# Values of the compressed attention branch: four heads in two rounded products, with the operands split and spread on VectorE and ScalarE

## The diff under test

The compressed values are kept as a high and a low rounded part instead of one 32-bit copy for each head. The hidden rows that they come from are written eight times over by ScalarE with a broadcast read, so that the product leaves the values in each block of 16 partitions. For each group ScalarE spreads them, one operation for each head in steps 0 to 3: it multiplies with a column that is one in the 16 partitions of that head (for the high and for the low part of the probabilities) and zero elsewhere. In steps 4 and 5 VectorE waits for the exponentials, rounds the probabilities and subtracts to get their low part, both laid side by side, in the same step as their maxima; the transposition turns high and low part together. ScalarE then copies the turned block in one operation, and two products of 512 columns, with the values' high part and with their low part, give all four heads. Two fills with zeros and three copies of the values on VectorE go, and a small fill comes.

```diff
--- before.py
+++ after.py
@@ -44,7 +44,7 @@
 LN_EPS, NORM_EPS = 1e-5, 1e-6
 LAM_INIT = 0.8 - 0.6 * math.exp(-0.3 * 0)
 PARAM_DMAS = 7
-GROUP_STEPS, QUARTER_STEPS = 62, 8
+GROUP_STEPS, QUARTER_STEPS = 64, 8
 
 
 U_AIN, U_GLU, U_AOUT, U_KV, U_NSA = 0, 4, 5, 7, 14
@@ -102,7 +102,7 @@
 _CONST = {}
 _at = 0
 for _name, _width in [("ident", P), ("steps", 16), ("causal", 3 * P), ("strict", P), ("later", P), ("ones", P),
-                      ("cos", TOK), ("sin", TOK), ("cmp_bias", NT * 16), ("cmp_valid", NT * 16)]:
+                      ("cos", TOK), ("sin", TOK), ("cmp_bias", NT * 16), ("cmp_valid", NT * 16), ("own_head", 4)]:
     _CONST[_name] = (_at, _width)
     _at += _width
 CONST_W = _at
@@ -138,6 +138,7 @@
     valid = (n * CSTRIDE + CBLOCK - 1 <= t) & (n < NCMP)
     put("cmp_valid", valid.astype(np.float32))
     put("cmp_bias", np.where(valid, 0.0, NEG).astype(np.float32))
+    put("own_head", (row % 64 // 16 == np.arange(4)[None, :]).astype(np.float32))
     put("steps", np.broadcast_to(PH * np.concatenate([np.arange(8), 8 * np.arange(8)]).astype(np.float32), (P, 16)))
     return c
 
@@ -250,29 +251,31 @@
     KW = kv("k_win_cols", [P, KVH, TOK])
     VS = kv("v_slc_rows", [P, NT, COLS])
     VW = kv("v_win_rows", [P, NT, COLS])
-    VC = kv("v_cmp_rows", [P, KVH, HD])
-    kv_end = (157 + 16) * K1 + 256 + 2048
+    VHL = kv("v_cmp_high_low", [P, 2, KVH, HD], F32R)
+    kv_end = (157 + 16) * K1 + 256 + 4096
     comp = region(kv_end, END)
 
     KVS = comp("kv_sums", [P, 10, COLS])
     KVC = at("kv_cmp", [P, 2, 2, CSTRIDE, TOK // CSTRIDE, 2, KVH], F32R, base + 112 * K1)
     GB = comp("gain_bias_half", [P, 2, DM // 2])
-    HS = comp("cmp_rows", [P, 2, P])
     HC = comp("cmp_hidden", [P, 2, 16, KVH])
     W2 = comp("cmp_w2", [P, 2, HD])
+    HCR = at("cmp_hidden_rows", [P, KVH, 8, 16], F32, placed["kv_sums"] + 12 * K1)
+    VBD = at("cmp_values_by_head", [P, 4, 2, HD], F32R, base + 124 * K1)
     nsa = region(kv_end, END)
     OB = nsa("branch_out", [P, 3, NT, COLS])
     ZB = nsa("z_tmp", [P, NT, COLS])
     QT = nsa("q_cols", [P, 4, TOK])
     PB_ = nsa("probs", [P, 2, 384])
     PTB = nsa("probs_cols", [P, 2, 384])
-    CP = nsa("cmp_probs", [P, 2, 4, 32])
+    CP = nsa("cmp_probs", [P, 2, 4, 16])
+    CHL = nsa("cmp_probs_high_low", [P, 2, 2, 64], F32R)
     GATE = nsa("gates", [P, NT, GATES])
     NM = nsa("neg_max", [P, 2, 8])
     RS = nsa("row_sum", [P, 2, 8])
     OS = nsa("out_scale", [P, 2, 8])
     YB = OB[:, 0, :, :]
-    PTC = nsa("cmp_probs_cols", [P, 2, 4, P])
+    PTC = nsa("cmp_probs_cols", [P, 2, P], F32R)
     GT = at("gate_cols", [P, TOK], F32, placed["probs"])
     GW = at("gate_w", [P, KT, GATES], F32, base + kv_end)
     GWS = at("gate_w_high_low", [P, KT, 2, 64], F32R, base + kv_end + 3 * K1)
@@ -352,6 +355,7 @@
     kv_added, kv_high, comp_turned = sem("kv_added"), sem("kv_high"), sem("comp_turned")
     comp_full, comp_act, comp_dve = sem("comp_full"), sem("comp_act"), sem("comp_dve")
 
+    hidden_zeroed, cmp_split, by_head = sem("hidden_zeroed"), sem("cmp_split"), sem("by_head")
     gate_split, gate_full, gate_tanh = sem("gate_split"), sem("gate_full"), sem("gate_tanh")
     gate_sum = sem("gate_sum")
     gw_in = sem("gw_in")
@@ -938,8 +942,9 @@
         pe.wait_ge(comp_act, 4)
         nc.tensor.matmul(BK[0][:, 0:NCMP * KVH], W2[:, 0, :], HC[:, 0, 0:NCMP, :].rearrange("p n h -> p (n h)"),
                          start=True, stop=True)
+        pe.wait_ge(hidden_zeroed, 1)
         for h in range(KVH):
-            ins_ = nc.tensor.matmul(BK[1][0:NCMP, h * HD:(h + 1) * HD], HC[:, 1, 0:NCMP, h], W2[:, 1, :],
+            ins_ = nc.tensor.matmul(BK[1][:, h * HD:(h + 1) * HD], HCR[:, h, :, :].rearrange("p r n -> p (r n)"), W2[:, 1, :],
                                     start=True, stop=True)
         ins_.then_inc(comp_full, 1)
 
@@ -989,12 +994,13 @@
                 ins_.then_inc(s_full, 1)
 
             def turn(n):
-                pe.wait_ge(p_ready, g * 10 + (n + 1))
                 if n:
                     pe.wait_ge(pt_ready, g * 10 + n)
                 if n in (4, 5):
-                    ins_ = nc.tensor.transpose(BK[2][:, 0:P], CP[:, n - 4, :, :].rearrange("p h n -> p (h n)"), ID)
+                    pe.wait_ge(cmp_split, g * 2 + (n - 3))
+                    ins_ = nc.tensor.transpose(BK[2][:, 0:P], CHL[:, n - 4, :, :].rearrange("p c n -> p (c n)").bitcast(F32), ID)
                 else:
+                    pe.wait_ge(p_ready, g * 10 + (n + 1))
                     for b in range(3):
                         ins_ = nc.tensor.transpose(BK[2][:, b * P:(b + 1) * P], PB_[:, n % 2, b * P:(b + 1) * P], ID)
                 ins_.then_inc(t_full, 1)
@@ -1004,9 +1010,10 @@
                 if n:
                     pe.wait_ge(o_read, g * 10 + n)
                 if n in (4, 5):
-                    for h in range(4):
-                        ins_ = nc.tensor.matmul(BK[3][:, h * P:(h + 1) * P], PTC[:, n - 4, h, :],
-                                                VC[:, g:g + 1, :].rearrange("p o d -> p (o d)"), start=True, stop=True)
+                    pe.wait_ge(by_head, 4 * (g + 1))
+                    for part_ in range(2):
+                        ins_ = nc.tensor.matmul(BK[3][:, :].rearrange("p (h d) -> p h d", h=4), PTC[:, n - 4, :], VBD[:, :, part_, :],
+                                                start=part_ == 0, stop=part_ == 1)
                 else:
                     v = VS if n < 4 else VW
                     for b, (t, k) in enumerate(((0, 0), (1, 0), (1, 1))):
@@ -1568,9 +1575,10 @@
             if s != 2:
                 return
             act.wait_ge(comp_turned, 1)
-            for i in range(2):
-                nc.scalar.activation(HC[:, i, 0:NCMP, :].rearrange("p n h -> p (n h)"), BK[2][:, 64 * i:64 * i + NCMP * KVH],
-                                     ACT.Gelu_apprx_tanh).then_inc(comp_act, 1)
+            nc.scalar.activation(HC[:, 0, 0:NCMP, :].rearrange("p n h -> p (n h)"), BK[2][:, 0:NCMP * KVH],
+                                 ACT.Gelu_apprx_tanh).then_inc(comp_act, 1)
+            copies = BK[2][:, 64:64 + NCMP * KVH].rearrange("p (n h) -> p h n", h=KVH).unsqueeze(2).to_broadcast([P, KVH, 8, NCMP])
+            nc.scalar.activation(HCR[:, :, :, 0:NCMP], copies, ACT.Gelu_apprx_tanh).then_inc(comp_act, 1)
 
         unit()
         unit(first=lambda: (half_copy(U_KV + 5, G_KV + 4, flat(KW[:, 0:2, :])), comp_rows()), extras=comp_hidden)
@@ -1608,12 +1616,14 @@
                 if n >= 2:
                     act.wait_ge(o_full, g * 10 + (n - 1))
                 if n in (4, 5):
-                    for h in range(4):
-                        own = slice(32 * h, 32 * h + 32)
-                        ins_ = nc.scalar.activation(PTC[own, n - 4, h, :], BK[2][own, 0:P], ACT.Copy)
-                    ins_.then_inc(pt_ready, 1)
+                    nc.scalar.activation(PTC[:, n - 4, :], BK[2][:, 0:P], ACT.Copy).then_inc(pt_ready, 1)
                 else:
                     nc.scalar.activation(PTB[:, n % 2, :], BK[2][:, 0:384], ACT.Copy).then_inc(pt_ready, 1)
+
+            def values_by_head(h):
+                act.wait_ge(comp_dve, 3)
+                nc.scalar.activation(VBD[:, h, :, :], VHL[:, :, bass.ds(g, 1), :].rearrange("p c o d -> p c (o d)"), ACT.Copy,
+                                     scale=const("own_head")[:, h:h + 1]).then_inc(by_head, 1)
 
             def z_tanh_(j):
                 act.wait_ge(slot_used, g * 32 + SLOTS * (U_NSA + 2 + j))
@@ -1629,6 +1639,8 @@
                         turned_probs(i - 1)
                     if i < 10:
                         probs(i)
+                    if i < 4:
+                        values_by_head(i)
                     if i == 12:
                         z_tanh_(0)
                     if i == 29:
@@ -2380,7 +2392,8 @@
         def gate_parts(s):
             if s == 0:
                 steps.inc(V.memset(KC[:, :, NCMP:16], 0.0))
-                steps.inc(V.memset(VC[:, :, :], 0.0))
+                steps.inc(V.memset(f32(VHL[64:P, 1, :, :]), 0.0))
+                V.memset(HCR[:, :, :, NCMP:16], 0.0).then_inc(hidden_zeroed, 1)
             if s == 4:
                 v.wait_ge(natural_done, 1)
                 v.wait_ge(gw_in, 16)
@@ -2393,12 +2406,9 @@
                 steps.wait()
                 v.wait_ge(comp_full, 1)
                 steps.inc(V.tensor_copy(KC[:, :, 0:NCMP], BK[0][:, 0:NCMP * KVH].rearrange("p (n h) -> p h n", h=KVH)))
-                for r in range(4):
-                    ins_ = V.tensor_copy(VC[32 * r:32 * r + NCMP, :, :].rearrange("p h d -> p (h d)"), BK[1][0:NCMP, :])
-                    if r == 3:
-                        ins_.then_inc(comp_dve, 1)
-                    else:
-                        steps.inc(ins_)
+                steps.link(V.tensor_copy(VHL[:, 0, :, :].rearrange("p h d -> p (h d)"), BK[1][:, :]))
+                V.tensor_tensor(VHL[0:64, 1, :, :].rearrange("p h d -> p (h d)"), BK[1][0:64, :],
```

(9 more changed lines are left out.)

## The program it belongs to

```python
def nsa_attention(q, k_cmp, v_cmp, k_slc, v_slc, k_win, v_win):
    ...
        s = jnp.einsum('bqghd,bngd->bghqn', qb, k_cmp).astype(f32)
        p_cmp = masked_softmax(s, cmp_end[None, :] <= t[:, None])
        o_cmp = jnp.einsum('bghqn,bngd->bqghd', p_cmp.astype(dtype), v_cmp)
    ...
        s = jnp.einsum('bqghd,bgqkd->bghqk', qb, ks).astype(f32)
        p = masked_softmax(s, valid)
        o_slc = jnp.einsum('bghqk,bgqkd->bqghd', p.astype(dtype), vs)
    ...
        o_win = jnp.einsum('bghqk,bkgd->bqghd', p.astype(dtype), vw)
        return o_cmp, o_slc, o_win

def nsa_mixer(x, w_in, w_out, shared):
    ...
    proj = x @ w_in
    ...
    o = jnp.stack(nsa_attention(q, *shared), axis=2)
    y = jnp.sum(gate[..., None] * o * jax.nn.silu(z), axis=2).reshape(bsz, seq, ATTN_WIDTH)
    return y @ w_out
```

## Where the time went without the edit

| | |
|---|---|
| median of 3 runs | 2002.69 us (2002.27 to 2003.2) |
| time of the profiled execution | 2003.04 us |
| its span in the trace | 2001.2 us |
| TensorE busy | 99% of the span |
| granted TensorE clock | 0.999 |

### Its profile

The page is one execution under the profiler, slowest core; times in us unless marked ns, Lnnn a source line. Parts: engine busy times, 40 slices in busy tenths (PEclk is TensorE's granted clock), DMA queues, the critical chain, the costliest instruction groups (busy, mean ns, idle before and its releaser), DMA issues.

```text
span 2001.2 us, 31101 instructions
## 1 busy us (share of the span) xinstructions
PE 1989.1 (99%) x11977; PEld 1728.7 (86%) x11977; DVE 1314.0 (66%) x1926; ACT 977.3 (49%) x1439; POOL 72.8 (4%) x84
## 2 busy tenths in 40 slices
PE   9999999999999999999999999999999999999998
PEld 8998889988888888888999988888888888888887
DVE  6998877566666666578767756555555545555555
ACT  5654555354545454455456456544344434434443
POOL 2000122000000000100000001000000000000000
PEclk9999999999999999999999999999999999999999
DMA  9337568546464645756555555566666666666663
GB/s 293 96 133 264 167 202 260 160 136 187 126 194 129 188 144 167 247 154 197 166 168 155 155 168 190 177 188 191 197 189 189 191 192 189 189 197 181 195 192 107
DMA packets 203220, 360.75 MB, mean 180 GB/s; under 512 B 25392, under 2 KB 33936, under 8 KB 202448
## 3 DMA queue, kind: packets, MB, share of 16 engines
q1 hardware_dynamic: 200944, 351.82, 57.1%
q0 software_dynamic: 1664, 5.97, 0.9%
q10 hardware_dynamic: 480, 1.10, 0.1%
HBM read 355.96 MB, written 2.10 MB: 179 GB/s over the span
## 4 chain that ended last, share of the span: by engine, by line
PE 87%; DVE 7%; issue 1%; ACT 1%; POOL 0%; POOLq 0%; DVEq 0%; ACTq 0%
PE acc L533 36%; PE acc L537 9%; PE banks L567 9%; PE acc L567 9%; PE banks L533 8%; PE banks L570 4%; PE acc L570 4%; DVE w_high_low L1864 2%; PE banks L1013 1%; PE banks L986 1%; PE acc L585 1%; PE acc L607 1%; PE banks L999 1%; PE banks L1065 1%; PE banks L1089 0%
## 5 line engine op out<-in xcount | busy, mean ns | idle before, releaser
L1864 DVE TENSOR_TENSOR w_high_low<-raw,w_high_low 128x1024 fp32r<-128x1024 f32 x646 | 791.1, 1233 | 598.9 <-ACT w_high_low L1232 596.3
L1232 ACT ACTIVATE w_high_low<-raw 128x1024 fp32r<-128x1024 f32 x646 | 680.1, 1059 | 710.5 <-PE acc L533 293.4
L533 PE MATMUL acc<-w_high_low,x_high_low 128*128 128x512 f32 x1608 | 387.2, 396 | 0.4 <-DVE w_high_low L1864 0.4
L533 PEld LDWEIGHTS acc<-w_high_low,x_high_low 128*128 128x128 f32 x1608 | 299.4, 188 | 63.2 <-issue 0.8
L533 PE MATMUL acc<-w_high_low,h_high 128*128 128x512 f32 x1088 | 292.1, 390 | 0.2 <-DVE w_high_low L1864 0.2
L537 PE MATMUL acc<-x_high_low,w_high_low 128*128 128x256 f32 x2064 | 261.5, 285 | 0.0
L537 PEld LDWEIGHTS acc<-x_high_low,w_high_low 128*128 128x128 f32 x2064 | 251.7, 191 | 1.8
L567 PE MATMUL acc<-x_high_low,w_high_low 128*128 128x512 f32 x768 | 241.9, 396 | 0.4
L567 PE MATMUL banks<-x_high_low,w_high_low 128*128 128x512 f32 x768 | 241.2, 395 | 0.0
L533 PEld LDWEIGHTS acc<-w_high_low,h_high 128*128 128x128 f32 x1088 | 203.0, 188 | 41.9 <-issue 0.6
L570 PEld LDWEIGHTS banks<-x_high_low,w_high_low 128*128 128x128 f32 x768 | 144.3, 188 | 34.1
(11 more groups left out here) (393 smaller groups left out, 1655.3 us busy)
## 6 DMA issues: line engine op xcount, KB each, us to landing
raw<-in_b_w_in SPq DMA_DIRECT2D x128, 512.0 KB, 3.8
raw<-in_w_mlp_in SPq DMA_DIRECT2D x128, 512.0 KB, 3.7
raw<-in_w_mlp_out SPq DMA_DIRECT2D x128, 512.0 KB, 4.7
raw<-in_w_in SPq DMA_DIRECT2D x96, 512.0 KB, 3.7
raw<-in_kv_w SPq DMA_DIRECT2D x48, 512.0 KB, 4.2
raw<-in_a_w_in SPq DMA_DIRECT2D x32, 512.0 KB, 6.2
raw<-in_b_w_out SPq DMA_DIRECT2D x32, 512.0 KB, 4.6
raw<-in_w_out SPq DMA_DIRECT2D x32, 512.0 KB, 4.7
```

Of the source, the lines that this page charges most:

```text
L533: ins_ = nc.tensor.matmul(PAIRS[pair][:, t, :], xa[:, kt + j, t * P:(t + 1) * P], wa[:, k, j, :], start=first and n == 0, stop=last and n ...
L1232: nc.scalar.activation(WH[:, s % SPLIT, :, :], RAW[:, s, :, :], ACT.Copy).then_inc(hi_ready, ticks_since(base_, p))
L1864: V.tensor_tensor(WL[:, k, :, :], RAW[:, p % SLOTS, :, :], WH[:, k, :, :].bitcast(F32), ALU.subtract).then_inc(lo_ready, ticks_since(base_ ...
```

## Measured

About level: a run takes 0.19% more time than it did.

The changed kernel takes 2006.38 us (2005.81 to 2007.25) against 2002.77 us for the kernel before on the same chip (medians of 18 executions each): a ratio of 1.0019, 95% interval 1.0012 to 1.0025. It is slower by 3.6 us, although it gives TensorE less to do. The profiled execution has a span of 2004.6 us, 3.4 us longer than before.

The account below looks back on a forecast made before the run. TensorE was taken to bound the kernel where the change acts. Waits of 1.75 us a group less 0.85 us won make 0.9 us, over three groups 2.6 us slower; forecast 2005.0 us, range 2000.5 to 2007.5.

Parts of the forecast that it names:

- prediction of a small loss: Whole kernel: 2005.0 us; chance 0.71 of staying within 0.2%, 0.25 of slower, 0.04 of faster by over 0.2%.
- TensorE saves 0.42 us in each of eight steps, 3.4 us at most: Compressed values on TensorE: two passes of 512 columns, 0.47 us, replace eight of 128, 0.89 us; 3.4 us won at most.
- The spreads delay each later step of the group: ScalarE in each group: four spreads, 1.4 us, behind a head's exponentials and ahead of weight rounding, delay all later probabilities.
- The estimate of 0.35 us for one: One 128x256 spread on ScalarE, back to back: 0.35 us, set between 0.26 us for 64 columns and 1.05 us for 1024.
- TensorE waits 0.85 us at the first compressed turning, 0.4 us at the second, 0.5 us behind: TensorE's waits in a group's compressed steps and behind them: 1.75 us together, less 0.85 us won.
- The time to spare: Lead of probabilities over TensorE's turning: 0.85 us at head 3, 1.10 us at the first compressed turning.
- Three groups lose 0.9 us, the first nearly nothing: Four attention groups: net 0.9 us lost in each of three, 2.6 us together; the first, with more slack, nearly nothing.
- the first group's slack: First attention group: more slack than the other three, so it loses nearly nothing.
- The split (VectorE's rounding and subtraction that make the low part of the compressed probabilities) adds about 0.55 us to the wait: Ahead of the first compressed turning: two VectorE operations of about 0.23 us in sequence take some 0.55 us.

## Review

### Why the prediction of a small loss was right, and somewhat too small

The main cause of the measured outcome, 3.6 us more, is the place of ScalarE's four spreads in each group, the operations that multiply the compressed values with the column of one head. They stand behind the exponentials of a head and ahead of the next weight rounding, on a chain that goes from rounding (ScalarE) to subtraction and maxima (VectorE) to exponentials (ScalarE) and back to rounding. Up to step 3 one round of that chain took 4.42 us before, and TensorE's own work in one step 4.45 us; behind the compressed steps a round took 4.89 us and TensorE's step 4.40 us. TensorE waits for the chain where it turns (transposes) the probabilities, and at the turning of step 7 in a middle group (the second or third of four) they had only 0.33 us to spare. Each spread adds 0.40 us, and four of them less 0.33 us make 1.27 us: such a group grew by 1.27 to 1.30 us. Putting these four operations alone into the kernel before took it from 2002.77 to 2006.41 us, as much as the whole change (2006.38 us); putting the spreads ahead of the exponentials in the changed kernel, with nothing taken out, took it to 1999.96 us.

Point by point:

- **TensorE saves 0.42 us in each of eight steps, 3.4 us at most.** Right: for the values of a compressed step two passes of 512 columns took 0.47 us where eight of 128 columns had taken 0.89 us. In the changed kernel nothing of it is seen in the time, since TensorE reaches the next turnings earlier and waits there longer. With the spreads put ahead of the exponentials, 0.85 us of it is kept in the first and in the last group, and 0.3 us in the two between, about the 0.33 us that was to spare.
- **The spreads delay each later step of the group.** Right, and the heart of it. The estimate of 0.35 us for one was low: an operation takes 0.50 us, and 0.40 us from its start to the next one's. The Trainium skill, "ScalarE: Activation LUTs", section "What ACT_TABLE_LOAD costs", gives 186 ns, 0.833 ns for each element and 93 ns for an operand that is a column, with 93 ns of overlap back to back; an estimate by it is 0.49 us, and 0.40 us in a row. The trace agrees.
- **TensorE waits 0.85 us at the first compressed turning, 0.4 us at the second, 0.5 us behind.** Near in the sum, and its parts lie elsewhere. The time to spare was read at the turning of head 3, as 0.85 us, of which 0.25 us is the handing over from ScalarE to TensorE, and at the first compressed turning, as 1.10 us, and not at step 7, where it is least. In the second group TensorE lost, with the saving of two steps left out, 0.58 us by the turning of step 3, where none was forecast, 0.53 us at step 4, 0.36 us at step 5, and 0.62 us at steps 6 and 7: 2.1 us, less 0.84 us saved, is the 1.27 us by which the group grew. Forecast were 1.75 us less 0.85 us.
- **Three groups lose 0.9 us, the first nearly nothing.** This term was mis-sized: 1.27 and 1.30 us in the middle groups, and 0.68 and 0.58 us in the first and the last, 3.83 us instead of 2.6 us. The 0.05 us of each spread that was missing add up, four to a group, and the first group's slack, taken to be enough, covered the turnings up to step 3 and no more. That 0.9 us came as near as it did is in part luck: the 0.55 us counted for the split, which cost nothing, made up for slack that was not there; four spreads of 0.35 us against the 0.33 us to spare would have made 1.07 us. The sum is also loose by itself: three times 0.9 us is 2.7 us, and 2002.7 + 2.6 is 2005.3 us and not 2005.0 us; no term stands for the difference.
- **The split (VectorE's rounding and subtraction that make the low part of the compressed probabilities) adds about 0.55 us to the wait.** Its length is right, 0.48 us from the end of the exponentials to its own end. That it costs time is not: with the split taken out of the changed kernel and the spreads left where they were, it took 2006.37 us. With it, TensorE waits at the compressed turnings; without it, at the turning behind them, until the same probabilities. And with the spreads ahead of the exponentials the split ends 0.6 us before TensorE needs it at the first compressed turning.

TensorE's waits as listed rose by 2.8 us (0.6 to 3.4 us), while the time that it really stood rose by some 7 us. Whoever had read the cause from that list could have named the split, the only new entry in it (1.4 us; the wait for the exponentials grew as much, from 0.6 to 2.0 us), and would have been wrong; the chain of waits of the second group has a spread in each of steps 0 to 3 and no split.

### What to carry to other kernels

Where two or more engines hand work round in a ring, compare the length of one round with the period of the engine that bounds the kernel. Where the rounds differ in length, follow both through the whole stretch and look for the hand-over with the least to spare. What an operation on a half idle engine adds inside the ring is paid in full once that is used up (here 1.60 us of spreads against 0.33 us), and it cost nothing at the point where that engine waits for the ring; the order of two calls decided 6.4 us here. And a saving on the bounding engine is worth only the slack that the ring still has: look at what else has to be ready by then before counting it.

### What the runs showed of the hardware that had not been expected

TensorE's busy time over the whole kernel does not show waits of this size. It was 1989.1 us before and 1989.4 us in the changed kernel, which has 3.4 us less of passes in it. In the 358 us from 402 us on, which hold the groups, TensorE's idle time rose from 0.6 to 3.8 us, about half of the 7.2 us by which its waits really grew. Waits of a few tenths of a microsecond are hidden in part or whole by the modelled end of the matmul ahead: in the second group the turning of head 2 started 0.22 us later, counted from the group's first turning, than before the change, and no wait is listed for it. The starts of like instructions in the two traces, subtracted, told where the time went: they add up to 3.48 us at the last turning, and the span grew by 3.4 us. The Trainium skill, "Perfetto Trace Analysis", section "Identifying the Most-Contended Engine", calls matmul busy time no good measure of how far a kernel is from its bound and names the busy share of the weight loads beside the arithmetic rate. Of the first the traces agree (99% in both kernels); the share of the weight loads was 86% before and after, so it did not tell the two apart either.
